# Nineteen projection units and a position transform as float32 matmuls on unsplit operands, in a hybrid encoder layer on eight cores

### What does this kernel compute?

```python
def hybrid_layer(x, ...):
    h = rms_norm(x, norm1_g)
    u_f, q, k, v, g = jnp.split(h @ w_in, ...)          # 512, 512, 512, 512, 2048 columns
    g = jax.nn.sigmoid(g.reshape(b, s, 2, D_MODEL) + b_gate)
    a_branch = fourier_mix(u_f) @ w_fa                   # real part of a 2-D DFT over positions and group channels
    n_branch = neighbourhood_attention(q, k, v, rpb) @ w_nb   # 8 x 16 window, 8 heads of 64
    x = x + (g[:, :, 0] * a_branch + g[:, :, 1] * n_branch) @ w_out
    h2 = rms_norm(x, norm2_g)
    val, gate = jnp.split(depthwise_conv_seq(h2 @ w_up, conv_w, conv_b), 2, axis=-1)
    return x + (jax.nn.silu(gate) * val) @ w_down        # then a final rms_norm
```

### What was edited?

- The 16 gate units and the first 3 query units are float32 matmuls straight from the raw buffer, on `xg`, the unsplit tokens scaled by the norm's gain: 8 matmuls a unit in place of 24. A raw buffer is free again when TensorE is through with its unit.
- The split form `hc` of the own tokens is still made, from `xg`, after the gates, for the last query unit and for values and keys.
- The position DFT is 8 float32 matmuls of 130 columns for each of 16 tiles, straight from `comb` and the unsplit table. They replace 8 of 260 and 8 of 130 columns. VectorE's sum of two halves goes.
- The own tokens' sum of squares is eight accumulated matmuls against ones, in place of a reduction by VectorE and one matmul.
- The token loads, squares, roots and scalings stand earlier in the order of the units. All squares of tokens are taken by ScalarE.
- Values and keys: the window's outer tokens (272 and 208 columns) are one matmul of 480; own tokens come first.
- Transposed values and probabilities stay unsplit, in one copy each, by ScalarE and VectorE in turn; their product is a float32 matmul.

```diff
-COUNTS = (("gate", 16), ("q", 3), ("dft", 16), ("q_last", 1), ("u", 4), ...
+COUNTS = (("gate", 16), ("q", 3), ("q_last", 1), ("u", 4), ...
+WHOLE = FIRST["q_last"]
...
-        TOKENS_AFTER = {1: (0, 1), 2: (2, 3), 3: (4,), 4: (5,), 5: (6,), 6: (7,), 8: (8,), 9: (9, 10), 10: (11,), 12: (12, 13),
-                        13: (14, 15)}
-        TABLES_AFTER = 15
+        TOKENS_AFTER = {1: (0, 1), 2: (2, 3), 3: (4, 5), 4: (6,), 5: (7,), 6: (8,), 7: (9, 10), 8: (11,), 9: (12,), 10: (13, 14),
+                        11: (15,)}
+        TABLES_AFTER = 14
-        SQUARES_AFTER = {0: (3,), 1: (4,), 2: (5,), 3: (6, 7), 6: (8, 9), 7: (10, 11), 10: (12,), 11: (13, 14), 12: (15,)}
-        ROOT_AFTER, SCALE_AFTER, SPLIT_AFTER = (0, 4, 8, 12), (1, 5, 9, 13), 14
+        SQUARES_AFTER = {0: (3,), 1: (4, 5), 2: (6,), 3: (7,), 4: (8,), 5: (9, 10), 6: (11,), 7: (12,), 8: (13, 14), 9: (15,)}
+        ROOT_AFTER, SCALE_AFTER, SPLIT_AFTER = (0, 3, 6, 9), (1, 4, 7, 10), 14
...
             def load_unit(s):
-                r = raw_index(s)
-                if r >= RAW:
-                    before = r - RAW
-                    wait_tail(sp, before if before < FIRST["dft"] else before + DFT_UNITS)
-                sp.dma_start(w_raw[:, r % RAW], a["weights"][r]).then_inc(raw_in[r % RAW], 16)
+                if s >= RAW:
+                    if s - RAW < WHOLE:
+                        sp.wait_ge(unit_done, s - RAW + 1)
+                    else:
+                        wait_tail(sp, s - RAW)
+                sp.dma_start(w_raw[:, s % RAW], a["weights"][s]).then_inc(raw_in[s % RAW], 16)
...
-                nc.scalar.activation(hc[:, 0, k], xc[:, k], ACT.Copy, scale=g1[:, k:k + 1]).then_inc(xc_head, 1)
-            head(1)
+                nc.scalar.activation(xg[:, k], xc[:, k], ACT.Copy, scale=g1[:, k:k + 1]).then_inc(xg_done, 1)
...
+            def whole(s, dst):
+                pe.wait_ge(raw_in[s % RAW], 16 * (s // RAW + 1))
+                for k in range(KD):
+                    if s == 0:
+                        pe.wait_ge(xg_done, k + 1)
+                    last = mm(dst, source(s)[:, k], xg[:, k], start=k == 0, stop=k == KD - 1)
+                last.then_inc(unit_done, 1)
...
                 if m == 0:
-                    pe.wait_ge(sumsq_in, 1)
-                    column_sum(7, tmp[:, 0], HALO)
+                    pe.wait_ge(sq_done, 1)
+                    for k in range(KD):
+                        ins = mm(ps[:, 7, 0:HALO], ones[:, :], sq_c[:, k], start=k == 0, stop=k == KD - 1)
+                    ins.then_inc(sum_mm, 1)
...
                     for n in range(NT):
-                        last = n == NT - 1
-                        mm(dst[:, 0:2 * HALF_K], left(0, 2 * n + r), tab[:, n, 2 * cs + r].rearrange("p a k -> p (a k)"),
-                           start=n == 0, stop=last)
-                        ins = mm(dst[:, 0:HALF_K], left(1, 2 * n + r), tab[:, n, 2 * cs + r, 0], start=False, stop=last,
+                        ins = mm(ps[:, 4 + d % 4, r * HALF_K:(r + 1) * HALF_K], comb[:, n, 2 * cs + r, m * P:(m + 1) * P],
+                                 position_table(tab)[:, n, 2 * cs + r], start=n == 0, stop=n == NT - 1,
                                  skip_group_check=True)
...
-                    three(ps[:, low, 0:LEFT], left, lambda z, k: ho[:, z, k, 0:LEFT], range(KD))
-                    three(ps[:, high, 0:OWN], left, lambda z, k: hc[:, z, k, 1:1 + OWN], range(KD))
-                    last = three(ps[:, high, OWN:OWN + RIGHT], left, lambda z, k: ho[:, z, k, LEFT:], range(KD))
+                    three(ps[:, own, 0:OWN], left, lambda z, k: hc[:, z, k, 1:1 + OWN], range(KD))
+                    if m == 0 and kind == "v":
+                        pe.wait_ge(xo_tail, KD)
+                    last = three(ps[:, outer, 0:OUTER], left, lambda z, k: ho[:, z, k], range(KD))
...
-                last = three(ps[:, 4 + t % 2, 0:2 * P], lambda x, c: v[0:CHUNK, x, half * CHUNKS + c, m * P:(m + 1) * P],
-                             lambda z, c: pT[0:CHUNK, t % 2, z, c].rearrange("p r q -> p (r q)"), range(CHUNKS))
+                for c in range(CHUNKS):
+                    last = mm(ps[:, 4 + t % 2, 0:2 * P], v[0:CHUNK, half * CHUNKS + c, m * P:(m + 1) * P],
+                              pT[0:CHUNK, t % 2, c].rearrange("p r q -> p (r q)"), start=c == 0, stop=c == CHUNKS - 1)
```

More of the change, by code:

```diff
@@ L83 @@
     UNITS += _n
-DFT_UNITS = 16
+DFT_TILES = 2 * KD
+WHOLE = FIRST["q_last"]
 RAW, RING = 3, 3
@@ L186, in encoder @@
                 ho = alloc(c2, "ho", [P, 2, KD, OUTER], F32R)
-            v = alloc(ctx, "v", [P, 2, HALVES * CHUNKS + SIDES, NA_W], F32R)
+            with ExitStack() as c2:
+                v = alloc(c2, "v", [P, HALVES * CHUNKS + SIDES, NA_W])
+            alloc(ctx, "outer_room", [P, 2 * KD * OUTER])
             with ExitStack() as c2:
@@ L297, in source @@
         def source(s):
[L299 to L302, removed]
+            return w_raw[:, s % RAW].rearrange("p (k c) -> p k c", c=P)
         def wait_tail(engine, s):
-            by_pool = [i for i in range(s + 1) if not tail_by_vector(i)]
-            by_dve = [i for i in range(s + 1) if tail_by_vector(i) or is_dft(i)]
+            by_pool = [i for i in range(WHOLE, s + 1) if not tail_by_vector(i)]
+            by_dve = [i for i in range(WHOLE, s + 1) if tail_by_vector(i)]
             if s in by_pool:
@@ L342, in v_turn, with v_place, v_by_act, wait_v @@
             return ps[:, b, 0:SIDES * P].rearrange("p (c f) -> p c f", f=P)
-        def v_place(m, j, part):
+        def v_place(m, j):
             rows = CHUNK if j < 2 else HALO_KEYS
             n = CHUNKS if j < 2 else SIDES
-            return v[0:rows, part, CHUNKS * j:CHUNKS * j + n, m * P:(m + 1) * P]
+            return v[0:rows, CHUNKS * j:CHUNKS * j + n, m * P:(m + 1) * P]
+        def v_by_act(m, j):
+            return (3 * m + j) % 2 == 0
+        def wait_v(engine, n):
+            engine.wait_ge(v_act, (n + 1) // 2)
+            if n > 1:
+                engine.wait_ge(v_dve, n // 2)
+        def wait_pT(engine, n):
+            engine.wait_ge(pT_act, (n + 1) // 2)
+            if n > 1:
+                engine.wait_ge(pT_dve, n // 2)
         TILES = HEADS * HALVES
@@ L419, in _ @@
                 sp.dma_start(gates[:, half], a["x_own"][:, half]).then_inc(xc_in[i], 16)
-            for s in range(1, FIRST["dft"]):
+            for s in range(1, FIRST["q_last"]):
                 load_unit(s)
@@ L485, in mask_bias @@
                 G.tensor_tensor(bias[:, n % 4], bias[:, n % 4], mask[:, n // 2 % HALVES], ALU.add).then_inc(bias_ready, 1)
-            for s in range(1, FIRST["nb"]):
+            channel_tails()
+            for s in range(WHOLE, FIRST["nb"]):
                 w_tails(s)
-                if s == FIRST["dft"] - 1:
-                    table_tails()
             pool.wait_ge(late_in, 16 * 5)
@@ L561, in norm_tile @@
             def norm_tile(i):
-                sumsq, mean, root, t, r = (norm_small[:, j] for j in range(5))
-                dve.wait_ge(sq_done, 1 + FOLD * (i + 1) - DVE_SQUARES)
-                norm(N_TILE + i, sumsq, mean, root, t, r)
+                sumsq, guess, root, t, r = (norm_small[:, j] for j in range(5))
+                mean, guess_ps, factor = (tile_norm(j) for j in range(3))
+                dve.wait_ge(sq_done, 1 + FOLD * (i + 1))
+                if i:
+                    dve.wait_ge(combined, 4 * (i - 1) + 2)
+                V.tensor_scalar(mean, sumsq, 1.0 / D, EPS, ALU.mult, ALU.add).then_inc(mean_done, 1)
+                dve.wait_ge(root_done, N_TILE + i + 1)
+                V.reciprocal(guess, root)
+                after(V.reciprocal(guess_ps, root))
+                after(V.tensor_tensor(t, guess, guess_ps, ALU.mult))
+                after(V.tensor_tensor(t, t, mean, ALU.mult))
+                after(V.tensor_scalar(factor, t, -0.5, 1.5, ALU.mult, ALU.add))
+                after(V.tensor_tensor(r, guess, factor, ALU.mult))
                 ready(tile_rstd)
@@ L707, in _ @@
                 dve.wait_ge(unit_done, FIRST["v"] + m + 1)
-                low, high = (ps[:, b] for b in kv_banks(m))
+                outer, own = (ps[:, b] for b in kv_banks(m))
                 dst = vT[:, m]
@@ L713, in _ @@
                     cols = slice(KEY_COL0[h], KEY_COL0[h] + KC)
-                    top = ROW_WIN // 2
+                    top, bottom = ROW_WIN // 2, ROW_WIN // 2 + OWN_ROWS
                     scale = window_rows(rstd_w)[:, :, cols]
-                    cuts.append((keys[:, 0:top], low[:, COL_WIN:LEFT].rearrange("p (r c) -> p r c", c=GRID_W)[:, :, cols],
-                                 scale[:, 0:top]))
-                    cuts.append((keys[:, top:], high[:, 0:(KEY_ROWS - top) * GRID_W].rearrange(
-                        "p (r c) -> p r c", c=GRID_W)[:, :, cols], scale[:, top:]))
+                    for rows, src in ((slice(top, bottom), own[:, 0:OWN]), (slice(0, top), outer[:, COL_WIN:LEFT]),
```

(91 more changed lines are left out.)

232 lines of the change are left out of this document (88 added, 144 removed).

### What did one profiled run look like?

How to read it: one execution, slowest core, us unless ns; L and a number is a source line. 1 busy time by engine, 2 the same in 40 slices (tenths; PEclk the granted TensorE clock), 3 DMA queues, 4 the chain that set the end, 5 groups by cost and what they waited for, 6 DMA issues and landing times.

```text
span 559.8 us, 9673 instructions; the slowest of 8 cores (546.1 to 559.8 us)
## 1 busy us (share of the span) xinstructions
PE 505.0 (90%) x3852; PEld 493.7 (88%) x3852; DVE 329.9 (59%) x628; ACT 302.4 (54%) x501; POOL 320.9 (57%) x151
## 2 busy tenths in 40 slices
PE   2697888998988999998798879999999999999994
PEld 2597788998988999998697769899999999999993
DVE  3979789889376695226767753565555555500025
ACT  5585684763565522126677335476666666643343
POOL 0563569887234343233631446678888888888850
PEclk9797768888888899999789979999999999999997
DMA  8989972006521412202423424446666555556622
GB/s 249 293 191 270 277 264 77 0 1 180 193 76 59 130 39 76 76 2 65 114 66 129 151 76 151 150 148 192 181 186 186 185 177 181 188 159 193 203 85 75
DMA packets 23948, 79.69 MB, mean 142 GB/s; under 512 B 2880, under 2 KB 6368, under 8 KB 23520
## 3 DMA queue, kind: packets, MB, share of 16 engines
q1 hardware_dynamic: 23904, 79.09, 46.1%
HBM read 78.03 MB, written 1.05 MB: 141 GB/s over the span
## 4 chain that ended last, share of the span: by engine, by line
PE 63%; DVE 13%; ACT 7%; DMA 7%; issue 5%; POOL 3%; SPq 0%; DVEq 0%; ACTq 0%
PE psum L1199 44%; PE psum L1492 11%; DMA w_raw<-in_weights 4%; PE psum L1255 4%; ACT w L935 2%; POOL w L471 2%; DMA st<-in_x_all 2%; DVE mixf L835 1%; PE psum L1257 1%; ACT comb L947 1%; DVE rt L607 1%; PE psum L1383 1%; DVE hc L829 1%; DVE prob L766 1%; DVE comb L550 1%
## 5 line engine op out<-in xcount | busy, mean ns | idle before, releaser
L471 POOL TENSOR_TENSOR w<-w_raw,w 128x1024 fp32r<-128x1024 f32 x112 | 269.5, 2412 | 194.4 <-ACT w L935 194.1
L935 ACT ACTIVATE w<-w_raw 128x1024 fp32r<-128x1024 f32 x114 | 120.3, 1056 | 103.6 <-PE psum L1199 46.7
L1199 PE MATMUL psum<-hc,w 128*128 128x258 f32 (+1 forms) x864 | 125.8, 311 | 23.0 <-DVE hc L538 10.7
L1199 PEld LDWEIGHTS psum<-hc,w 128*128 128x128 f32 x864 | 121.3, 219 | 25.3 <-issue 10.7
L1199 PE MATMUL psum<-h,w 128*128 128x258 f32 x1056 | 128.5, 284 | 1.0 <-POOL w L471 1.0
L1199 PEld LDWEIGHTS psum<-h,w 128*128 128x128 f32 x1056 | 128.1, 189 | 1.2 <-POOL w L471 1.2
L1492 PE MATMUL psum<-hid,w 128*128 128x256 f32 x528 | 62.9, 280 | 0.8 <-DVE w L514 0.7
L1492 PEld LDWEIGHTS psum<-hid,w 128*128 128x128 f32 x528 | 62.4, 188 | 1.2 <-DVE w L514 0.9
L1199 PE MATMUL psum<-ho,w 128*128 128x272 f32 (+1 forms) x384 | 48.7, 287 | 0.0
L858 DVE TENSOR_TENSOR upf<-psum,rstd 128x258 f32<-128x258 f32 x44 | 18.7, 426 | 49.7 <-PE psum L1199 49.6
L1199 PEld LDWEIGHTS psum<-ho,w 128*128 128x128 f32 x384 | 47.4, 196 | 0.5 <-issue 0.5
(11 more groups left out here) (171 smaller groups left out, 670.2 us busy)
## 6 DMA issues: line engine op xcount, KB each, us to landing
w_raw<-in_weights SPq DMA_DIRECT2D x114, 512.0 KB, 4.5
st<-in_x_all SPq DMA_DIRECT2D x16, 512.0 KB, 10.3
bias<-in_bias SPq DMA_DIRECT2D x16, 220.0 KB, 2.8
comb<-in_x_outer SPq DMA_DIRECT2D x1, 1920.0 KB, 12.0
tab_raw<-in_tab SPq DMA_DIRECT2D x1, 1040.0 KB, 10.1
gates<-in_x_own SPq DMA_DIRECT2D x2, 516.0 KB, 8.2
x<-in_x_own SPq DMA_DIRECT2D x1, 1032.0 KB, 5.5
out_y<-y SPq DMA_DIRECT2D x4, 256.0 KB, 2.3
```

Of the source, the lines that this page charges most:

```text
L471: G.tensor_tensor(place(s, 1)[..., cols], source(s)[..., cols], f32(place(s, 0))[..., cols], ALU.subtract).then_inc(w_tail, 1)
L935: nc.scalar.activation(place(s, 0), source(s), ACT.Copy).then_inc(w_head, 1)
L1199: last = mm(dst, left(x, k), right(z, k), start=start and n == 0 and (x, z) == SPLIT[0], stop=stop and n == len(ks) - 1 and (x, z) == SPLI ...
```

### What were the times without the change?

| | |
|---|---|
| time, median of 3 runs | 561.43 us (557.8 to 562.6) |
| profiled execution | 561.88 us, span of its slowest core 559.8 us |
| spans of the eight cores | 546.1 to 559.8 us |
| mean granted TensorE clock of that core | 0.913 of full speed |
| busy: TensorE, weight load, VectorE, ScalarE, GpSimd | 505.0, 493.7, 329.9, 302.4, 320.9 us |
| weight tails by GpSimd, 128 x 1024 | 112, of 2412 ns each |
| weight heads by ScalarE, 128 x 1024 | 114, of 1056 ns each |
| loads | 79.09 MB; 235 to 290 GB/s in each 20 us up to 80 us |

### Faster or slower?

Faster: a run takes 4.1% less time than it did.

The kernel after takes 0.959 of the time before (95% interval 0.951 to 0.966). The medians are 541.6 us (536.6 to 548.0) and 560.7 us. In some executions of several kernels of this study a pair of cores had a mean granted clock of 0.93 and ended later; the ratios leave those out, and of after 536.6 and 536.8 us are left (the medians of all executions give 0.966). So some 23 us went, where 5.6 had been forecast.

What follows compares the result with a forecast made beforehand. TensorE and the loads were taken to share the limit up to the position transform, which TensorE mostly fills. Terms of -0.6 - 5 - 2 - 1 + 3 summed to -5.6 us: 556 us, between 547 and 567.

Steps and rivals of the forecast that it cites:

- position transform: Position transform on TensorE: 128 float32 matmuls of 130 columns take 34.3 us, the same as before, so no gain.
- The price of a float32 matmul: Float32 stages on TensorE: 0.99 us for 480 columns, 2.06 ns a column, 4.26 us a unit of eight.
- The nineteen units: First stage: nineteen units take 80.9 us in float32, the transform can begin at 94.9 us, no gain.
- The look-ahead of weights: Weight loads into three raw buffers freed by TensorE, beside a token stream filling the DMA engines: costs 3 us.
- Values and keys: Values and keys: three matmuls become two per step, 192 fewer at about 27 ns fixed cost, saving 5 us.
- Attention: Attention: unsplit values and probabilities shorten its turns by about 2 us.
- The other side: Float32 stage: clock near 0.75, waits for weights, 4.7 us a unit, end near 569 us; slower by over 1%: 0.25.

Runs made afterwards that it cites:

- the later part alone: Kernel before with only the edits to values, keys and attention (two matmuls a step, unsplit transposed values and probabilities): 547.97 us, ratio 0.983 to before.
- the first stage alone: Kernel before with only float32 nineteen units and position transform, new token order and eight-matmul column sum; values, keys, attention as before: median 551.8 us beside 558.05.

### Why was the prediction wrong?

The kernel took 0.959 of before (0.951 to 0.966), near 538 us by the ratio, and its four executions had a median of 541.6 us; 556 us were forecast, in a range that began at 547. The direction was right, the size four times too small.

**The main cause.** The forecast said that the position transform stays as long as it was: 34.3 us of float32 matmuls for 34.3 us of split ones. The stretch from its first matmul to `u` is 9.6 us shorter (41.1 to 31.5), the largest piece of the gain. Before, on cores at a full clock, it was set by waits between engines and not by TensorE's work. Each of sixteen tiles needed from VectorE half of a weight split (0.68 us), the sum of two halves (0.68 us) and a subtraction (0.48 us), with copies by ScalarE between them and the other half of the split by GpSimd; TensorE was busy for 4.3 to 4.6 of 5.0 us. In float32 on unsplit operands a copy and the subtraction are left, and TensorE is full. On a core at full clock (core 4), the 9.6 us are made up like this: about 4 are waits within the 35.3 us of matmuls, 1.7 what 3.4 us at half the clock cost near their start, behind a wait of 2.9 us for GpSimd, 3.1 the time behind them up to `u`, with a wait of 2.2 for the last subtraction, and only 0.9 are TensorE's own work (128 x 0.231 = 29.6 us to 28.7).

Two runs show it from both sides. With a third of the transform's passes left out of the kernel before, and all splits and sums kept, the stretch fell by 1.5 us only and the kernel to 0.997 of before. With 1.4 us of idle VectorE work a tile added to the kernel after, TensorE's work unchanged, the stretch grew from 31.5 to 35.9 us on the cores at full clock. That is as much VectorE work as before had, and it brings back 4.4 of the 9.6 us. How the rest divides between ScalarE's copies, GpSimd's halves and the order of the waits was not isolated.

**The step that failed first: the row was read on a core with a lower clock.** The page and the rows were those of core 3, whose granted clock was 0.81 there. On it the transform was bound by TensorE: no gaps between its matmuls, 34.3 us. Cores 0, 4, 5 and 7, at a clock of 1.00 in all but 3.4 us near its beginning, took no less time (35.9 us on core 0, 35.3 us on the others), and had waits of 2.4 us or more in it. This row of core 0 has them, with the 2.9 us ahead of the first matmul:

```profile
L1255 PE MATMUL psum<-tab,w 128*128 128x260 f32 x128 | 32.5, 347 | 5.7 <-POOL w L471 4.3 <-DVE mask L636 1.3
```

So on the faster cores the other engines took over as the bound, and the profile before showed that, had its windows of this stage been opened on a second core.

**The price of a float32 matmul** was taken from the same core: 0.99 us for 480 columns, 2.06 ns a column, at a clock of 0.81. (The chain counts the last 0.99 us of a matmul that took 1.16 us there and 0.97 us on the six cores at 1.00.) For that clock the price is right: with the nineteen units split again in the kernel after, cores 4 and 5 had a clock of 0.81 in the transform, and its 128 float32 matmuls took the forecast 34.3 us.

```profile
96.62 34.30 PE L1235 MATMUL psum<-tab,comb 128*128 128x130 f32 x256
```

But the same price was put on every stage, without asking for its clock, and after has a clock of 1.00 on all cores there. The matmuls take 28.75 us, 0.225 each in place of 0.268, and a unit takes 3.54 to 3.59 us in place of 4.26. The Trainium skill ("FP8 and Floating Point Precision", section "TensorE Precision Notes") says that true FP32 is four passes through the array. By it 130 columns would be 4 x 130 at 2.4 GHz, an estimate of 0.217 us. The trace agrees, with 0.225.

**The nineteen units** were to bring nothing (94.9 us to the transform instead of 95.5). The transform begins at 90.1 us on the slowest core and at 89.3 us in the median of the cores, where 93.7 is the median before. The step that missed is the same price: the units were put at 80.9 us and took 71.9 us on the slowest core. That the matmuls become dearer was right: a unit in a row without waits goes from 2.92 to 3.54 us at full clock. But the waits for split weights went, and with them a cost that stood in the time of before: TensorE ran at its lower level, 1.2 GHz, for a while where it had waited. A mean granted clock of 0.91 in 40 us is 7 us at that level. The granted clock of core 0 in the first three stretches of 40 us, before:

```profile
0.00:40.00 40.00, 22.89 (x148) 22.11 (x149) 26.92 (x37) 25.66 (x39) 15.04 (x10) 0.91 0.85 255
40.00:80.00 40.00, 32.29 (x241) 31.68 (x239) 34.17 (x39) 27.22 (x46) 23.70 (x10) 0.91 0.87 272
80.00:120.00 40.00, 34.94 (x267) 33.55 (x268) 37.75 (x46) 24.32 (x33) 29.42 (x19) 0.96 0.12 40
```

and after:

```profile
0.00:40.00 40.00, 29.52 (x124) 25.31 (x125) 16.03 (x33) 20.80 (x37) 0.20 (x4) 1.00 0.85 238
40.00:80.00 40.00, 34.44 (x154) 28.50 (x154) 32.88 (x42) 21.59 (x38) 1.01 (x1) 1.00 0.80 274
80.00:120.00 40.00, 40.00 (x317) 38.75 (x316) 9.50 (x26) 10.77 (x19) 7.08 (x3) 1.00 0.20 68
```

With the units split again in the kernel after, waits for GpSimd were 13.8 us on core 0, the clock from 40 to 80 us 0.83, and the transform began at 97.4 us; the kernel took 0.971 of before (0.967 to 0.975), so the whole units are worth about 1.2%, with intervals that all but touch. The Trainium skill ("TensorE: Matmul & The Clock Gate", section "HAM oscillation — how this bites in real kernels") describes this: waits between groups of matmuls gate the array's clock again, and the next group starts cold. The clock of the first 80 us agrees, 0.91 with the waits and 1.00 without them.

**The look-ahead of weights** halved, and 3 us were put on it. TensorE waits 5.6 us for the load of weights on the slowest core, in the stretch with the tokens' stream. Over the cores it is 2.9 to 6.6 us. That term was right in kind and a little small.

**Values and keys** were to save 5 us by a third of the matmuls. On core 0, at a full clock, the three shapes took 72.8 us before (25.8, 24.4 and 22.6) and the two take 67.6 after: 5.2 us. It holds, in part by luck: the fixed cost of 27 ns was worked out at 2.4 GHz from a core that had a clock of 0.81 in part of that stage, and the same working on core 0 gives 24 ns and 4.6 us. Besides, only 2.7 us are left at the first transpose (83.3 to 80.6 from the first matmul of `fa`); a wait of 1.3 us inside took some back, and the rest was not traced.

**Attention** was to save about 2 us. The stretch from the first transpose to `up` is 4.3 us shorter, 96.9 to 92.6, the term mis-sized by half. The kernel before with the part on values, keys and attention alone took 0.983 of before, 9.5 us.

**The other side.** The forecast named a lower clock in a denser float32 stage as its strongest risk. In the profile after, the clock was 1.00 on seven cores and 0.96 to 1.00 on the eighth up to 120 us: with the waits gone it rose instead. In two of the four executions of after it came in part: a pair of cores had a mean clock of 0.93, and the kernel took 546.4 and 548.0 us, far from the 569 named.

**What stays open.** `up` and `down`, whose instructions the change doesn't touch, are about 3 us shorter (203.6 to 200.6 with the final norm). Their matmuls themselves are quicker on all eight cores at a clock of 1.00: the 1056 of 258 columns take 127.1 us in place of 128.5, the 528 of 256 columns 60.6 to 60.9 in place of 62.6 to 62.9. The same 3 us show with the later part alone and not with the first stage alone. The only thing seen that the kernels with this gain share there is that the buffers behind `halo_pT` lie 128 bytes lower in each partition. It wasn't tested, and no term of the forecast stood for it.

### What carries over to other kernels?

Before a matmul stage is priced by its columns, read it on two cores with different granted clocks: if it is not shorter on the faster one, another engine sets it there, even where TensorE shows no gap on the slower one. A busy share of 5.00 in 5.00 can hold waits; compare an instruction's length with the shortest of its kind. A split of a float32 product into three faster ones is paid on the other engines; at 258 columns it saved 0.6 us of 3.5 a unit on TensorE, and that was lost again in waits for the engines that do the splitting. A wait of TensorE can cost its length and then a slower clock behind it, so prices from rows go only with the clock of their stretch.

### What did the runs show of the hardware?

A float32 matmul on unsplit operands costs, at a clock of 1.00, 0.225 us at 130 columns and 0.44 us at 258 (3.54 us a unit of eight); three split matmuls of 258 cost 0.365 us (2.92 us for eight such groups). The ratio is 1.21, so splitting buys TensorE a sixth at this size. In the transform it buys nothing: the two split matmuls of 260 and 130 columns, which did the work of one float32 matmul of 130, cost 0.231 us. At a granted clock of 0.81 both ways cost 0.267 us.

Cores often lose clock in pairs. In the profile before, cores 2 and 3 have 0.916 and 0.913 and the others 0.954 or more. In the run with loaded VectorE it is cores 0 and 1:

```profile
core 0: 548.6 us, clock 0.929
core 1: 545.0 us, clock 0.928
core 2: 539.2 us, clock 0.973
core 3: 531.2 us, clock 0.983
```

In the stretches concerned the granted clock is 0.81. The Trainium skill ("TensorE: Matmul & The Clock Gate", section "Seeing it yourself") gives a state of 13/16 (81.2%) for it and says that it takes the whole die; here two of a die's four cores had it, and the others did not. One execution of the kernel with loaded VectorE does fit the page, with mean clocks of 0.85 to 0.86 on all four cores of a die and 575.0 us. Before, it hardly mattered: core 2 ended at 554.1 us beside a median of 553.8, and the transform stretch of cores 2 and 3 was 40.4 and 39.1 us, not longer than the 41.1 of the median. With the float32 transform it does: with the units split again, its stretch took 37.3 us on cores 4 and 5 and 31.5 us on the others, and the matmuls in it 34.3 us in place of 28.75, 1.19 times as long. With the loaded VectorE it is 37.3 us on cores 0 and 1 as well, beside 35.6 to 36.6 on the others, and these two ended at 548.6 and 545.0 us beside 531.2 to 541.7. A stage that TensorE bounds follows TensorE's clock, one that another engine bounds does not.
